# Expert gathers that fetch 4 picks of 32 tokens, summed four at a time on the column groups of TensorE

### What is the reference?

```python
def blk(xb):
    qh = (xb @ wq).reshape(PEER_BLOCK, PEER_HEADS, 2, PEER_DKEY // 2)
    s = jnp.einsum('thcd,hckd->thck', qh, keys).astype(jnp.float32)
    sv, si = lax.top_k(s, PEER_TOPK)
    cand = (sv[:, :, 0, :, None] + sv[:, :, 1, None, :]).reshape(PEER_BLOCK, PEER_HEADS, -1)
    cidx = (si[:, :, 0, :, None] * PEER_NKEYS + si[:, :, 1, None, :]).reshape(PEER_BLOCK, PEER_HEADS, -1)
    sc, pos = lax.top_k(cand, PEER_TOPK)
    eidx = jnp.take_along_axis(cidx, pos, axis=-1)
    gw = jax.nn.softmax(sc, axis=-1)
    hpre = jnp.einsum('td,thkd->thk', xb, u_tab[eidx])
    act = (jax.nn.gelu(hpre.astype(jnp.float32), approximate=False) * gw).astype(xb.dtype)
    return jnp.einsum('thk,thkd->td', act, v_tab[eidx])
# y = h + peer(n2)
```

### Which lines change?

In the prompt turns a gather no longer fetches one pick of 128 tokens: partition 32j + t of gather 4q + g fetches pick 4q + j of token 32g + t. For this the expert numbers and gates, found as before with one token to a partition (`own`), are copied across partitions by four small matmuls into `ps_r` and eight copies into `spread`. The tokens for the dot products are held in four buffers, one per 32-token group, each with its 32 tokens four times. The stationary matrix of a sum is 128x32 (`fold` times the weight), its result goes to the 32 partitions of its token group, and four gathers are summed together, so slots come free four at a time. There are 11 slots for 12, 8 diagonals for 4, and one `ps_y` for two. In the sample turns the gathers are as before, but they too are summed in fours.

```diff
-    SLOTS = 12
-    DIAGS = 4
+    SLOTS = 11
+    DIAGS = 8
+    G = P // NS
...
+        copies4 = sb("copies4", [P, G, G, NS])
         wq, keysT = sb("wq", [P, KD, PH * 256]), sb("keysT", [P, 2 * PH, NKEY])
         rows = sb("rows", [P, SLOTS, 2 * D])
-        n2r, n2u, n2T = sb("n2r", [P, D]), sb("n2u", [P, 2, D]), sb("n2T", [P, KD, P])
+        n2r, n2u, n2T = sb("n2r", [P, D]), sb("n2u", [P, G, D]), sb("n2T", [P, KD, P])
...
-        E, gates = sb("E", [P, 4, K], u32), sb("gates", [P, 4, K])
+        own = sb("own", [P, 2, 2, K])
+        spread, E = sb("spread", [P, 4, 2, K]), sb("E", [P, 4, K], u32)
         dots, gel, w = sb("dots", [P, 2, K]), sb("gel", [P, 2, K]), sb("w", [P, 2, K])
-        diag = sb("diag", [P, DIAGS, P])
-        ps_y, ps_t = pb("ps_y", [P, 2, D]), pb("ps_t", [P, KD, P])
-        ps_q, ps_s = pb("ps_q", [P, 512]), pb("ps_s", [P, 512])
+        diag = sb("diag", [P, DIAGS, NS])
+        ps_y, ps_t = pb("ps_y", [P, D]), pb("ps_t", [P, KD, P])
+        ps_q, ps_s, ps_r = pb("ps_q", [P, 512]), pb("ps_s", [P, 512]), pb("ps_r", [P, 512])
...
+        def group(turn, k):
+
+            return k % G if turn < NT * PH else 0
...
-            def load_u(tile):
-                if tile >= 2:
-                    sp.wait_ge(dot_done, K * first_of(tile - 1))
-                if tile < NT:
-                    sp.dma_start(n2u[:, tile % 2], d["n2"][tokens(tile), :]).then_inc(n2u_in[tile % 2], 16)
-                else:
-                    for i in range(PACK):
-                        sp.dma_start(n2u[i * NS:(i + 1) * NS, tile % 2], d["n2"][tokens(tile), :]).then_inc(n2u_in[tile % 2], 16)
-
-            load_u(0)
-            sp.dma_start(h[:], d["h"][tokens(0), :]).then_inc(h_in, 16)
+            def load_u(tile, g):
+                if tile:
+                    turn = first_of(tile) - 1
+                    sp.wait_ge(dot_done, K * turn + 3 * G + g + 1)
+                for j in range(G):
+                    sp.dma_start(n2u[j * NS:(j + 1) * NS, g], d["n2"][tile * P + g * NS:tile * P + (g + 1) * NS, :]).then_inc(n2u_in[g], 16)
+
+            def load_h(tile):
+                sp.dma_start(h[0:width(tile)], d["h"][tokens(tile), :]).then_inc(h_in, 16)
+
+            for g in range(G):
+                load_u(0, g)
+            load_h(0)
             for tile in range(TILES):
                 n = width(tile)
                 if tile + 1 < TILES:
                     sp.wait_ge(n2_t, tile + 1)
                     sp.dma_start(n2r[0:width(tile + 1)], d["n2"][tokens(tile + 1), :]).then_inc(n2r_in, 16)
-                    load_u(tile + 1)
                     sp.wait_ge(h_used, tile + 1)
-                    sp.dma_start(h[0:width(tile + 1)], d["h"][tokens(tile + 1), :]).then_inc(h_in, 16)
+                    load_h(tile + 1)
+                    for g in range(width(tile + 1) // NS):
+                        load_u(tile + 1, g)
...
-                        pool.wait_ge(v_done, p - SLOTS + 1)
+                        pool.wait_ge(v_done, (p - SLOTS) // G + 1)
...
                 if k == 0:
-                    act.wait_ge(gate_done, turn + 1)
+                    act.wait_ge(E_done, turn + 1)
+                    if turn >= NT * PH:
+                        act.wait_ge(gate_done, turn + 1)
                 act.wait_ge(gel_done, p + 1)
-                nc.scalar.mul(w[:, j, k:k + 1], gel[:, j, k:k + 1], gates[:, turn % 4, k:k + 1]).then_inc(w_done, 1)
+                nc.scalar.mul(w[:, j, k:k + 1], gel[:, j, k:k + 1], spread[:, turn % 4, 1, k:k + 1]).then_inc(w_done, 1)
 
             def diagonal(turn, k):
                 p, j = turn * K + k, turn % 2
                 act.wait_ge(w_done, p + 1)
                 if p >= DIAGS:
-                    act.wait_ge(v_done, p - DIAGS + 1)
-                if turn < NT * PH:
-                    nc.scalar.mul(diag[:, p % DIAGS, :], ident[:], w[:, j, k:k + 1]).then_inc(diag_done, 1)
-                else:
-                    if p == NT * PH * K:
-                        act.wait_ge(fold_done, PACK)
-                    nc.scalar.mul(diag[:, p % DIAGS, 0:NS], fold[:], w[:, j, k:k + 1]).then_inc(diag_done, 1)
+                    act.wait_ge(v_done, (p - DIAGS) // G + 1)
+                if p == 0:
+                    act.wait_ge(fold_done, PACK)
+                nc.scalar.mul(diag[:, p % DIAGS, :], fold[:], w[:, j, k:k + 1]).then_inc(diag_done, 1)
 
             def outputs(tile):
                 act.wait_ge(y_sum, tile + 1)
                 if tile:
                     act.wait_ge(y_stored, 16 * tile)
                 n = width(tile)
-                nc.scalar.copy(yo[0:n], ps_y[0:n, tile % 2]).then_inc(y_done, 1)
+                nc.scalar.copy(yo[0:n], ps_y[0:n]).then_inc(y_done, 1)
...
+                    if k == 0 and turn and closes(turn - 1):
+                        outputs(tile_of(turn - 1))
                     weights(turn, k)
                     diagonal(turn, k)
...
-                    if k == 3 and turn and closes(turn - 1):
-                        outputs(tile_of(turn - 1))
...
+            nc.vector.tensor_copy(copies4[:], ident[:].rearrange("p (g t) -> p g t", g=G).unsqueeze(2).to_broadcast([P, G, G, NS])).then_inc(copies4_done, 1)
...
-                    nc.vector.scalar_tensor_tensor(out=e, in0=picked[:, 0], scalar=float(NKEY), in1=picked[:, 1],
-                                                   op0=ALU.mult, op1=ALU.add).then_inc(E_done, 1)
+                    if turn >= 2 and turn < NT * PH:
+                        dve.wait_ge(r_done, turn - 1)
+                    into, done = (mine[:, 0], own_done) if turn < NT * PH else (E[:, turn % 4], E_done)
+                    nc.vector.scalar_tensor_tensor(out=into, in0=picked[:, 0], scalar=float(NKEY), in1=picked[:, 1],
+                                                   op0=ALU.mult, op1=ALU.add).then_inc(done, 1)
...
+                    nc.vector.tensor_scalar(mine[:, 1], ex[:], erec[:, 0:1], None, ALU.mult).then_inc(gate_done, 1)
+
+            def take_spread(turn):
+                dve.wait_ge(r_done, turn + 1)
+                src = ps_r[:].rearrange("p (g c q j) -> p g c q j", g=G, c=2 * G, q=G)
+                for j in range(G):
+                    at = slice(j * NS, (j + 1) * NS)
+                    into = spread[at, turn % 4].rearrange("p c (q g) -> p g c q", g=G)
+                    for c in range(2):
+                        nc.vector.tensor_copy(into[:, :, c], src[at, :, c, :, j]).then_inc(spread_done, 1)
+                dve.wait_ge(spread_done, 2 * G * (turn + 1))
+                nc.vector.tensor_copy(E[:, turn % 4], spread[:, turn % 4, 0]).then_inc(E_done, 1)
...
-                p, tile = turn * K + k, tile_of(turn)
-                if k == 0 and opens(turn):
-                    dve.wait_ge(n2u_in[tile % 2], 16 * (tile // 2 + 1) if tile < NT else 16 * (tile // 2 + PACK))
+                p, tile, g = turn * K + k, tile_of(turn), group(turn, k)
+                if opens(turn) and k == g:
+                    dve.wait_ge(n2u_in[g], 16 * G * (tile + 1))
...
+                if turn == 0:
+                    take_spread(0)
...
+                    if k == 2 and turn + 1 < NT * PH:
+                        take_spread(turn + 1)
...
-            def sum_row(turn, k):
+            def spread_picks(turn):
+                if turn == 0:
+                    pe.wait_ge(copies4_done, 1)
+                pe.wait_ge(own_done, turn + 1)
+                pe.wait_ge(gate_done, turn + 1)
+                if turn:
+                    pe.wait_ge(spread_done, 2 * G * turn)
+                for g in range(G):
+                    last = nc.tensor.matmul(ps_r[:, P * g:P * g + 2 * K], copies4[:, g].rearrange("p j t -> p (j t)"),
+                                            own[:, turn % 2].rearrange("p c k -> p (c k)"), start=True, stop=True)
+                last.then_inc(r_done, 1)
+
+            def sum_rows(turn, k):
                 p, tile = turn * K + k, tile_of(turn)
-                n, y = width(tile), ps_y[:, tile % 2]
-                if k == 0 and opens(turn):
+                n = width(tile)
+                if k == G - 1 and opens(turn):
                     pe.wait_ge(h_in, 16 * (tile + 1))
-                    if tile >= 2:
-                        pe.wait_ge(y_done, tile - 1)
-                    for c in range(2):
-                        last = nc.tensor.matmul(y[0:n, 512 * c:512 * c + 512], ident[0:n, 0:n], h[0:n, 512 * c:512 * c + 512],
+                    if tile:
+                        pe.wait_ge(y_done, tile)
+                    for b in range(2):
+                        last = nc.tensor.matmul(ps_y[0:n, 512 * b:512 * b + 512], ident[0:n, 0:n], h[0:n, 512 * b:512 * b + 512],
                                                 start=True, stop=False, skip_group_check=True)
                     last.then_inc(h_used, 1)
                 pe.wait_ge(diag_done, p + 1)
                 end = closes(turn) and k == K - 1
-                for c in range(2):
```

(42 more changed lines are left out.)

### Where does the old version spend its time?

One profiled execution on the slowest core, in us unless ns is written; L12 is line 12 of the kernel. 1 busy time (PEld: TensorE's weight loads), 2 busy tenths in 40 slices (PEclk: granted clock), 3 DMA queues, 4 the chain that ended last, 5 costly groups with the idle time before them and its releaser, 6 DMA issues. The chain is left out here.

```text
span 5941.2 us, 55349 instructions
## 1 busy us (share of the span) xinstructions
PE 4848.2 (82%) x17762; PEld 3079.4 (52%) x17762; DVE 2600.4 (44%) x5524; ACT 1804.7 (30%) x4697; POOL 1595.2 (27%) x1401
## 2 busy tenths in 40 slices
PE   7999999956644448987996888888888888888898
PEld 6888888856544338983433333333333333333353
DVE  2111111146344432102224666666666666666664
ACT  3111111123223221102222444444444444444433
POOL 0000000025334301001002444444444434444433
PEclk9999999965566565558998999999999999999989
DMA  7989888711132322235216999999999999999988
GB/s 251 298 272 307 270 281 268 235 62 56 57 98 83 87 59 110 101 124 218 95 55 274 421 421 421 421 421 421 420 419 416 416 416 411 418 414 414 406 356 355
DMA packets 315418, 1640.60 MB, mean 276 GB/s; under 512 B 41240, under 2 KB 85912, under 8 KB 173272
## 3 DMA queue, kind: packets, MB, share of 16 engines
q0 software_dynamic: 167344, 1179.45, 48.7%
q1 hardware_dynamic: 112416, 236.91, 11.8%
q10 hardware_dynamic: 35456, 221.91, 11.5%
HBM read 1551.85 MB, written 315.93 MB: 314 GB/s over the span
## 5 line engine op out<-in xcount | busy, mean ns | idle before, releaser
L2385 PE MATMUL ex_ps_y<-ex_rows,ex_diag 128*128 128x512 f32 (+1 forms) x4224 | 2028.3, 613 | 402.1 <-ACT ex_diag L2181 383.4
L2307 DVE CUSTOM_DVE_ANT_0 ex_rows<-ex_rows,ex_n2u 128x1024 f32<-128x1024 f32 x1056 | 1294.5, 1226 | 940.8 <-DMA ex_rows<-scratch_uv,ex_E 931.0
L2133 POOL DMA_INDIRECT ex_rows<-scratch_uv,ex_E x1056 | 1157.8, 1096 | 1723.1 <-PE ex_ps_y L2385 1493.4
L2385 PEld LDWEIGHTS ex_ps_y<-ex_rows,ex_diag 128*128 128x128 f32 (+1 forms) x4224 | 729.2, 188 | 1604.0 <-ACT ex_diag L2181 939.7
L307 PE MATMUL pj_ps<-pj_w_hi,pj_nT 128*128 128x470 f32 (+1 forms) x3456 | 784.2, 378 | 22.1 <-PE pj_ps L307 14.0
L307 PEld LDWEIGHTS pj_ps<-pj_w_hi,pj_nT 128*128 128x128 f32 (+1 forms) x3456 | 622.1, 181 | 149.5 <-issue 32.0
L2169 ACT ACTIVATE ex_gel<-ex_dots 128x1 f32<-128x1 f32 x1056 | 213.8, 202 | 1366.2 <-DVE ex_dots L2307 1365.1
L211 DVE COPY pj_zo<-pj_ps 128x470 f32<-128x470 f32 (+1 forms) x108 | 69.7, 645 | 897.6 <-PE pj_ps L307 752.8
L2181 ACT ACTIVATE ex_diag<-ex_ident,ex_w 128x128 f32<-128x128 f32 x1024 | 411.0, 401 | 50.8 <-PE ex_ps_y L2385 17.9
L307 PE MATMUL pj_ps<-pj_w_lo,pj_nT 128*128 128x470 f32 (+1 forms) x1728 | 406.3, 377 | 0.0
L211 ACT COPY pj_zo<-pj_ps 128x470 f32<-128x470 f32 (+1 forms) x108 | 59.6, 552 | 996.8 <-PE pj_ps L307 622.7
(11 more groups left out here) (362 smaller groups left out, 4651.0 us busy)
## 6 DMA issues: line engine op xcount, KB each, us to landing
pj_w<-in_w_in POOLq DMA_DIRECT2D x24, 1880.0 KB, 14.2
scratch_z<-pj_zo SPq DMA_DIRECT2D x192, 235.0 KB, 8.7
scratch_uv<-in_peer_u ACTq DMA_DIRECT2D x8, 4096.0 KB, 21.2
scratch_uv<-in_peer_v ACTq DMA_DIRECT2D x8, 4096.0 KB, 38.9
scratch_uv<-in_peer_u ACTq DMA_DIRECT2D x4, 8192.0 KB, 37.7
scratch_uv<-in_peer_v ACTq DMA_DIRECT2D x4, 8192.0 KB, 69.0
out_dk_s<-in_cache_dil_k ACTq DMA_DIRECT2D x8, 4088.0 KB, 44.4
out_dv_s<-in_cache_dil_v ACTq DMA_DIRECT2D x8, 4088.0 KB, 56.3
```

Source lines behind the costliest of these rows:

```text
L2133: pool.indirect_dma_start(out=rows[:, p % SLOTS, :], out_offset=None, in_=d["uv"], in_offset=bass.IndirectOffsetOnAxis(ap=E[:, turn % 4, k ...
L2307: nc.vector.tensor_tensor_reduce(out=row, in0=row, in1=n2u[:, tile % 2], scale=1.0, scalar=0.0, op0=ALU.mult, op1=ALU.add, accum_out=dots[ ...
L2385: last = nc.tensor.matmul(y[0:n, 512 * c:512 * c + 512], diag[:, p % DIAGS, 0:n], rows[:, p % SLOTS, D + 512 * c:D + 512 * c + 512], start ...
```

### How long did it take before?

| | before |
|---|---|
| median of 3 runs | 5937.07 us |
| profiled execution | 5942.84 us, span 5941.2 us |
| share of the span PE, DVE, ACT, POOL | 82%, 44%, 30%, 27% |
| moved by DMA | 1640.60 MB, mean 276 GB/s |
| gathers (software queue) | 167344 packets, 1179.45 MB, 48.7% of 16 engines |
| first and last dot product of the experts | 3208.3 us, 5932.7 us |

### Faster or slower?

Slower: a run takes 1.8% more time than it did.

The changed kernel takes 6042.16 us (median of 4 runs, 6038.82 to 6044.61) against 5935.15 us of before on the same chip: 107 us more, ratio 1.018 with a 95% interval of 1.0163 to 1.0198. The profiled execution has a span of 6037.1 us, 95.9 us over the one of before. The profiled run of before came 6.8 us later to the experts stage (its first load, of `n2r`, is issued at 3160.0 us there and at 3153.2 us here), in code that the change leaves alone; counted from that load to the end the two differ by 102.7 us.

The account below looks back on a forecast made before the run. The prediction took the DMA engines as the bound and summed 5937 + 29 (token bytes) + 8 (stops at tiles) + 3 (spread) - 5 (won back at sample turns) = 5972 us, range 5940 to 6030.

Parts of the forecast that it names:

- What bounds the kernel: Prompt part of the experts stage: DMA engines set the pace, share 1.01 at 415 GB/s; PE, 421 of 500 us, doesn't.
- The extra bytes: Token loads of the prompt tiles: 2 MB for 0.5 MB per tile, 29 us for 8 tiles.
- The failed step: Pricing of the added token loads from the kernel before: 3.6 us of all engines per 1.5 MB.
- The borders: At each prompt tile, dot products stop 5 to 10 us for tokens, 7 gathers outstanding: 1 us per tile, 8 us.
- the spread: Ahead of the first gather: copying expert numbers and gates across partitions costs 3 us.
- The 5 us hoped for from a lighter TensorE: Around the sample turns, where DMA idles some 32 us: a lighter PE may win back 5 us.
- The slow side: If four sums don't overlap, slots come free too late: a gap of 1 to 2 us per turn, above 6040 us.

### Why was the prediction wrong?

The main cause: the kernel is bound by DMA, and the change loads the tokens of each 128-token tile in 16 transfers of 128 KB that each write 32 neighbouring partitions, and while those run, every DMA packet of the core takes about 1.5 times as long (a gather's 8 KB packet 0.47 us for 0.31). At each of the seven borders between prompt tiles the kernel moves 283 GB/s instead of 421, with the DMA engines busy all the time (share 1.02), for some 27 us. With as many transfers of the same size aimed at every fourth partition (of other rows, so that most dot products use other tokens) the kernel took 5982.5 instead of 6042.2 us, so 59.6 us of the 107 us are this effect. In that run DMA moved 1021.64 MB between 3240 and 5700 us, 24.0 MB more than the 997.60 MB of the changed kernel: 57 us at 421 GB/s. Cutting the single 128-partition token load of the kernel before in four such transfers, with no other edit, cost 15.5 us (5949.6 for 5934.2 us).

- **What bounds the kernel.** That DMA sets the pace and TensorE doesn't was right: after the change TensorE has work for 237 us of 500 instead of 421, and the kernel is slower.
- **The extra bytes.** The prediction took 2 MB instead of 0.5 MB per tile as 29 us. With one buffer of 128 rows loaded per tile the kernel took 5955.7 us, with the full bytes at full rate (loads onto every fourth partition) 5982.5 us: 26.8 us for the seven later tiles, or 25.7 us when each is taken against the kernel before on its own chip. By the rate, 7 x 1.57 MB / 421 GB/s is 26 us. This term was nearly right; it counted the first tile's load too, though it said that this falls before the gathers.
- **The failed step.** The extra bytes were priced with the packet time of a load that writes all 128 partitions (0.16 us per 4 KB). The new loads write 32, their packets take 0.23 us, and, what no term of the sum had, the gathers beside them go from 0.31 to 0.47 us. Together that is the 59.6 us. It was to be seen in the trace of before: the sample tile is loaded in just this way there, and the 5 us windows beside it fall to 351, 283 and 345 GB/s.
- **The borders.** The prediction had 8 us for dot products that stop for their tokens while 7 slots are outstanding. VectorE does wait longer (5 us between dot products there), and GpSimd waits 17.9 us for slots, but DMA stays full (share 1.02), so these waits follow from the slowed packets and don't add to them. With the loads spread over the partitions and all slots freed in fours, the border runs at 418 GB/s, though VectorE still waits 43 us in all for tokens. DMA moved 0.6 MB less between 3240 and 5700 us there than with one load per tile (1021.64 for 1022.20 MB), so this term was worth 1 to 2 us.
- **The rest.** With the token loads back to one transfer of 128 rows per tile (the other three buffers keep the first tile's tokens), 21.5 us of the 107 us stay, where the prediction had about 6 us (8 for the borders, 3 for the spread, 5 won back). The profiled runs, counted from the stage's first load to the end, differ by 19.6 us. Of these, 3.1 us lie ahead of the first dot product (51.4 for 48.3 us), which is what the spread was priced at. Some 6 us come after the last one: it comes at 5935.1 us of a span of 5950.0 us there, and at 5932.7 of 5941.2 us before; the last group of sums alone takes 8.4 us for 1.9. Another 10 us lie between the first and the last dot product (2734.5 for 2724.4 us). They show as lost DMA time: between 3240 and 5700 us that run moved 3.8 MB less than the kernel before (1022.20 for 1026.01 MB), 9 us at 421 GB/s. Which part of the change loses them (11 slots for 12, slots freed in fours) no run tells.
- **The 5 us hoped for from a lighter TensorE** near the sample turns came at most in part. Over 150 us there DMA moves 332 GB/s for 321 before (share 0.82 for 0.79), worth 4 us, and 325 GB/s with one token load per tile, worth 1 us, although TensorE's work fell from 145 to 94 and 99 us.
- **The slow side it did name**, above 6040 us if four sums don't overlap, gave nearly the measured time for a reason that doesn't hold: the sums do overlap, as the rows in the last section show.

The range ended at 6030 us; the measured time lies 12 us above it. Of the 70 us that the forecast of 5972 us lacks, 59.6 us are the slowed packets, and most of what is left is the 15 us by which the rest was priced too low.

### What carries over to other kernels?

When DMA is the bound, price a transfer by which partitions it writes as well as by its bytes: 32 or 64 neighbouring partitions cost this kernel a third of the whole DMA rate while they ran, also for the traffic beside them, and as many rows on every fourth partition cost only their bytes. (No run here has such a layout with the right tokens in it, so what a correct kernel would gain is open.) Look at the GB/s, not only at the DMA share: 1.02 stood beside both 283 and 421 GB/s. Before replicating data across partition blocks, look for a load of that form in the trace you have; here one was in it.

### What did the runs show of the hardware?

**Where a transfer writes sets its rate, and that of its neighbours.** Onto 32 neighbouring partitions: 283 GB/s (the changed kernel), 295 (the same with four different blocks of rows), 296 (the kernel before with its load cut in four, 4541 to 4549 us). Onto 64 neighbours: 278. Onto every fourth partition or all 128: 418 and 421.
**Four sums do run at once on the four column groups.** One sum group of the kernel after, at full clock in the first row and at a clock that fell to 0.50 in the second (timeline of TensorE):

```profile
4533.04 1.92 PE L2429 MATMUL ex_ps_y<-ex_rows,ex_diag 128*32 128x512 f32 x16 [1.93 <-ACT ex_diag L2195]
...
4555.57 3.64 PE L2429 MATMUL ex_ps_y<-ex_rows,ex_diag 128*32 128x512 f32 x16 [8.95 <-ACT ex_diag L2195]
```

Sixteen matmul instructions for four gathers took 1.92 us; in the kernel before, the four of a single gather took 1.90 us at the end of its trace:

```profile
5934.95 1.90 PE L2385 MATMUL ex_ps_y<-ex_rows,ex_diag 128*32 128x512 f32 x4 [0.55 <-ACT ex_diag L2185]
```

So the change does what it says on TensorE, four times over. In the sample turns all four sums go to one column group, and there sixteen took 7.05 us, after the last weight of the program and so on the path to its end:

```profile
6025.72 7.05 PE L2429 MATMUL ex_ps_y<-ex_rows,ex_diag 128*32 128x512 f32 x16 [1.24 <-ACT ex_diag L2195]
```

**A less busy TensorE lost its clock.** The granted clock of 4500 to 5000 us fell from 1.00 to 0.64, with busy time from 421 to 237 us; at the lower level, 1.2 GHz, a sum group takes 3.64 us instead of 1.92. A group covers four gathers, which arrive one per 2.7 us, so at either level it is done long before the next is due; in the run with loads onto every fourth partition the border had a clock of 0.68 and DMA still moved 418 GB/s.
